# The low weight parts of a mixer layer computed on GpSimd instead of VectorE

## The diff under test

GpSimd gets a `split` of its own. After the first round's ten low parts in the mixer it makes the low parts of the next 26 slabs, the four of `w_out` included, in order; VectorE no longer makes these. For the second branch (`DIFF`) VectorE multiplies gate and branch output and counts `multiplied`, and GpSimd adds the product to `z_sb` and counts `merged`; the PSUM banks are released after the products. Before the first slabs of the next layer VectorE waits until GpSimd has made the last of its low parts. ScalarE, TensorE and the loads keep their programs.

```diff
+            def split(k):
+                if k >= TOTAL:
+                    return
+                slot, width = k % SLOTS, width_of(k)
+                pool.wait_ge(high_ready, k + 1)
+                pool.tensor_tensor(w_lo[:, slot, 0:width], raw[:, slot, 0:width], w_hi[:, slot, 0:width].bitcast(F32),
+                                   ALU.subtract).then_inc(low_ready, 1)
...
                 if kind == MIXER:
...
+                    s0 = first_slab[n]
+                    pool.wait_ge(low_ready, s0 + ROUND[0].stop + 4)
+                    for steps in ROUND[1:]:
+                        if branch_slab(DIFF, 1) in steps:
+                            for half in range(2):
+                                for tt in range(NT):
+                                    pool.wait_ge(merged, 4)
+                                    pool.wait_ge(multiplied, 2 * half + tt + 1)
+                                    y = z_sb[:, tt, half * 512:(half + 1) * 512]
+                                    pool.tensor_tensor(y, y, gates[:, tt, half * 512:(half + 1) * 512], ALU.add).then_inc(merged, 1)
+                        for d in steps:
+                            split(s0 + d + 4)
...
                                 if b == MOBA:
                                     nc.vector.tensor_tensor(y, gates[:, tt, at], src[tt][:], ALU.mult).then_inc(merged, 1)
+                                elif b == DIFF:
+                                    nc.vector.tensor_tensor(gates[:, tt, at], gates[:, tt, at], src[tt][:], ALU.mult).then_inc(multiplied, 1)
                                 else:
-                                    dve.wait_ge(merged, 4 * b)
+                                    dve.wait_ge(merged, 8)
                                     step(nc.vector.tensor_tensor(gates[:, tt, at], gates[:, tt, at], src[tt][:], ALU.mult))
                                     nc.vector.tensor_tensor(y, y, gates[:, tt, at], ALU.add).then_inc(merged, 1)
-                            dve.wait_ge(merged, 4 * b + 2 * half + 2)
+                            if b == DIFF:
+                                dve.wait_ge(multiplied, 2 * half + 2)
+                            else:
+                                dve.wait_ge(merged, 4 * b + 2 * half + 2)
                             nc.vector.engine_nop().then_inc(pair_read[tile % 2], 2)
...
-                        if u > 0:
-                            slabs(ROUND[u][:1])
                         if u + 1 < 3 * HEADS:
                             weights_of(u + 1)
-                        if u > 0:
-                            slabs(ROUND[u][1:])
...
-                    slabs(ROUND[3 * HEADS])
                     pair_out(3 * BC - 1, bank[7][:, 0:S])
                     for d in ROUND[-1]:
                         if ends(d) is not None:
                             tile_out(ends(d))
-                        split(s0 + d + 4)
                     evacuate_input(inputs_before(n) + 1, HALVES_FIRST)
+                    dve.wait_ge(low_ready, s0 + 36)
                     for d in range(KC // 2 - 2):
                         split(s0 + 32 + d + 4)
```

More of the change, by code:

```diff
@@ L184, in two_block_kernel @@
         gated = sem("gated")
+        multiplied = sem("multiplied")
         merged = sem("merged")
@@ L1212, in tiles @@
                                 tile_out(ends(d))
-                    def slabs(steps):
-                        for d in steps:
-                            split(s0 + d + 4)
                     for d in ROUND[0]:
```

## What the kernel has to compute

```python
h = x @ w_in                      # queries, keys, values of three branches, and the gates
o_m = moba_attention(...)         # 6 heads
o_d = diff_attention(...)         # 6 heads
o_s = stick_breaking_attention(...)  # 6 heads
gates = sigmoid(g + b_gate)
merged = (gates[:, :, 0] * (merge_heads(o_m) @ w_br_moba)
          + gates[:, :, 1] * (merge_heads(o_d) @ w_br_diff)
          + gates[:, :, 2] * (merge_heads(o_s) @ w_br_sb))
return merged @ w_out
```

## The kernel as it stood

| | |
|---|---|
| time, median of 3 runs | 1751.63 us (1751.37 to 1758.67) |
| the profiled execution's own time | 1758.67 us |
| its span | 1757.0 us |
| TensorE busy | 1683.7 us, 96% |
| VectorE busy | 971.9 us, 55% |
| ScalarE busy | 755.1 us, 43% |
| GpSimd busy | 44.3 us, 3% |

### Profiler output for the unedited kernel

The page is one execution under the profiler, slowest core; times in us unless marked ns, Lnnn a source line. Parts: engine busy times, 40 slices in busy tenths (PEclk is TensorE's granted clock), DMA queues, the critical chain, the costliest instruction groups (busy, mean ns, idle before and its releaser), DMA issues.

```text
span 1757.0 us, 21254 instructions
## 1 busy us (share of the span) xinstructions
PE 1683.7 (96%) x8310; PEld 1408.4 (80%) x8310; DVE 971.9 (55%) x1016; ACT 755.1 (43%) x914; POOL 44.3 (3%) x56
## 2 busy tenths in 40 slices
PE   7999999898799998999999999989999998999999
PEld 6888797776678886888799888878888887888887
DVE  5554557575565546554466655457555455555542
ACT  4554344545244433443334444336444344444431
POOL 1000100000010000000000000001000010000000
PEclk9999999998899999999999999999999988899999
DMA  9565563343356653665456565546565541036551
GB/s 289 170 212 192 173 205 115 96 146 135 127 168 190 218 186 109 219 196 184 158 180 192 168 191 199 184 157 206 177 195 190 168 167 43 1 96 206 180 188 48
DMA packets 226072, 290.88 MB, mean 166 GB/s; under 512 B 10516, under 2 KB 203728, under 8 KB 225872
## 3 DMA queue, kind: packets, MB, share of 16 engines
q1 hardware_dynamic: 226000, 289.87, 50.6%
HBM read 288.78 MB, written 1.05 MB: 165 GB/s over the span
## 4 chain that ended last, share of the span: by engine, by line
PE 90%; DVE 6%; ACT 2%; issue 1%; POOL 1%; DMA 0%; DVEq 0%; ACTq 0%
PE bank L1566 28%; PE bank L1568 27%; PE bank L1567 27%; DVE w_lo L974 2%; PE bank L1679 2%; PE bank L1991 1%; PE bank L1575 1%; PE bank L1966 1%; PE bank L1976 1%; DVE x_sb L995 1%; DVE xT_lo L980 1%; ACT w_hi L628 1%; ACT xT_hi L634 0%; PE bank L2006 0%; DVE xc_lo L1320 0%
## 5 line engine op out<-in xcount | busy, mean ns | idle before, releaser
L974 DVE TENSOR_TENSOR w_lo<-raw,w_hi 128x2048 fp32r<-128x2048 f32 x268 | 612.2, 2289 | 391.2 <-ACT w_hi L628 390.1
L628 ACT ACTIVATE w_hi<-raw 128x2048 fp32r<-128x2048 f32 x268 | 507.7, 1901 | 262.2 <-PE bank L1568 256.4
L1566 PE MATMUL bank<-w_hi,xT_lo 128*128 128x512 f32 (+1 forms) x1328 | 532.8, 401 | 30.1 <-DVE xT_lo L980 17.3
L1568 PE MATMUL bank<-w_hi,xT_hi 128*128 128x512 f32 (+1 forms) x1328 | 522.5, 393 | 0.0
L1567 PE MATMUL bank<-w_lo,xT_hi 128*128 128x512 f32 (+1 forms) x1328 | 521.9, 393 | 0.0
L1566 PEld LDWEIGHTS bank<-w_hi,xT_lo 128*128 128x128 f32 x1328 | 254.6, 192 | 84.9 <-DVE xT_lo L980 20.1
L1568 PEld LDWEIGHTS bank<-w_hi,xT_hi 128*128 128x128 f32 x1328 | 253.9, 191 | 53.9
L1567 PEld LDWEIGHTS bank<-w_lo,xT_hi 128*128 128x128 f32 x1328 | 254.7, 192 | 49.5
L1566 PE MATMUL bank<-w_hi,hT_lo 128*128 128x512 f32 x528 | 209.0, 396 | 0.0
L1568 PE MATMUL bank<-w_hi,hT_hi 128*128 128x512 f32 x528 | 208.4, 395 | 0.0
L1567 PE MATMUL bank<-w_lo,hT_hi 128*128 128x512 f32 x528 | 208.4, 395 | 0.0
(11 more groups left out here) (247 smaller groups left out, 1259.3 us busy)
## 6 DMA issues: line engine op xcount, KB each, us to landing
raw<-in_ffn_w_gate_up_dram SPq DMA_DIRECT2D x176, 512.0 KB, 4.7
raw<-in_ffn_w_down_dram SPq DMA_DIRECT2D x132, 512.0 KB, 4.2
raw<-in_ffn_w_gate_dram SPq DMA_DIRECT2D x44, 512.0 KB, 4.0
raw<-in_ffn_w_up_dram SPq DMA_DIRECT2D x44, 512.0 KB, 5.0
raw<-in_w_in_dram SPq DMA_DIRECT2D x44, 512.0 KB, 4.8
raw<-in_conv_w_in_dram SPq DMA_DIRECT2D x24, 512.0 KB, 4.5
raw<-in_kv_w_dram SPq DMA_DIRECT2D x12, 512.0 KB, 4.3
raw<-in_w_out_dram SPq DMA_DIRECT2D x8, 512.0 KB, 4.8
```

Source lines behind the costliest of these rows:

```text
L628: nc.scalar.activation(w_hi[:, slot, 0:width], raw[:, slot, 0:width], ACT.Copy).then_inc(high_ready, 1)
L974: nc.vector.tensor_tensor(w_lo[:, slot, 0:width], raw[:, slot, 0:width], w_hi[:, slot, 0:width].bitcast(F32), ALU.subtract).then_inc(low_r ...
L1566: nc.tensor.matmul(o, x_lo, wh, start=first, stop=False, skip_group_check=shared)
L1568: return nc.tensor.matmul(o, x_hi, wh, start=False, stop=last_one, skip_group_check=shared)
```

## Measured

The edit cost 0.61% of the run time.

The change made the kernel slower: 1764.44 us as the median of 4 runs (1763.92 to 1766.58), against 1754.78 us (1751.37 to 1758.67) for the kernel before, a ratio of 1.0061 with a 95% interval of 1.0042 to 1.0080 (the ratios here and below are estimated from the single runs, so they are not those of the two medians). The profiled execution before had lost time elsewhere (its granted clock was 0.96 from 1500 us on, that of the kernel after 1.00), so the cost is best read at the mixer's end. The end is marked by VectorE's first residual addition behind the mixer.

A forecast was written before the change was run, and what follows sets the result against it. TensorE sets the mixer's time, its visible waits going back to VectorE. Gains of 4.6 to 6, about 4 and 2 us make 11 to 12, less 2 for late slabs: net 10 us, 1751.6 to about 1741, range 1728 to 1757.

The forecast's parts named there:

- the two engines block each other: Rival in the mixer: VectorE's 17 later score chains each wait half a GpSimd split, 2.7 us; about 1788 us, chance 0.07.
- The gain at the mixer's end, 4.6 to 6 us: Mixer's end: without two VectorE splits ahead of the low input parts, TensorE resumes 4.6 to 6 us earlier.
- The gain of about 4 us on TensorE's wait for low weight parts: Mixer: of TensorE's 8.0 us of waits for low weight parts, about 4 should go.
- The gain of 2 us forecast behind the gating products: Mixer: of TensorE's 2.7 us wait for the release behind the gating products, 2 should go.
- GpSimd's rate: Mixer: at 5.39 us per 2048 columns, 26 splits take 132 us of about 200 us, so GpSimd keeps up on average.
- The estimate of 110 us: Mixer: the 26 GpSimd splits by the skill's 4497 ns for a two-input operation of this size.
- The rival in which two inputs double the 5.39 us: Mixer: 264 us of GpSimd splits on a 200 us stage, about 60 us more, 1810 us; no separate chance given.

## Afterwards

### Why the prediction was wrong

The prediction was 1741 us, about 10 us faster, with a range of 1728 to 1757 us; the time was 1764.44 us, outside the range and on the other side.

**The main cause.** A VectorE operation that reads two SBUF inputs, or scales an fp32 tensor from SBUF to SBUF, and that starts while a GpSimd split runs, does not finish until the split ends. The change laid 26 GpSimd splits of 3.5 to 4.6 us among VectorE's many short operations; seven groups of equal operations grew by 52.6 us in sum, a scaling of two values per partition from 170 to 2573 ns on average. TensorE's waits for attention weights rose from 1.2 to 16.7 us, all its waits from the mixer's start to its end from 27.0 to 39.0 us, and between the mixer's first round of splits and its end 11.8 us were lost. Two runs show that it is this and not the splits' lateness. With the splits cut in quarters, each slab took longer (5.31 against 4.63 us), but the kernel took 1745.7 us against 1752.09 for the kernel before in the same series. With the kernel before left whole and 26 unused GpSimd operations added at the same moments, it took 1779.75 us.

**The step that failed.** The prediction named this rival, that the two engines block each other, priced it at 1788 us, and gave it a chance of 0.07, because three VectorE splits ran from 216.00 to 224.22 us although GpSimd's operation is recorded until 219.42. It compared their end with the end that the record of GpSimd would demand, and did not compare their 8.22 us with three times a split alone, 3 x 2.29 = 6.87 us. In the timeline of the kernel before, the first of the three stands like this, and so does a split beside the same GpSimd operation at the program's start:

```profile
216.00 3.81 DVE L974 TENSOR_TENSOR w_lo<-raw,w_hi 128x2048 fp32r<-128x2048 f32 x1 [1.00 <-ACT w_hi L628]
```
```profile
8.26 5.38 POOL L606 TENSOR_SCALAR x_sb<-x_sb 128x2048 f32<-128x2048 f32 x1 [4.23 <-PE bank L1575]
10.68 3.37 DVE L974 TENSOR_TENSOR w_lo<-raw,w_hi 128x2048 fp32r<-128x2048 f32 x1 [1.16 <-ACT w_hi L628]
```

The first took 3.81 us against 2.29: it was held for 1.52 us. In the kernel after, GpSimd's operation was not running at that place, and the three splits took 6.70 us. GpSimd's record of 5.39 us is longer than the hold, since VectorE was free 3.5 us after its start (216.00 + 1.52 - 214.03). The split at 10.68 us was held for 1.08 us and so was free at 11.76 us, again 3.5 us after GpSimd's start, and one at 494.61 us, which took 3.36 us beside GpSimd's operation from 492.17 us, gives 3.5 us too. So the row that was read as evidence against blocking was evidence for it. The Trainium skill (SBUF — State Buffer, section "SBUF: two separate sides") says that VectorE and GpSimd share a pair of ports, that a VectorE operation with two SBUF inputs or in a two-port mode and a GpSimd operation that reads SBUF exclude each other for the whole instruction, and that the loser waits. The prediction named this and held that the trace did not bear it out. The trace of the kernel after agrees with it: the additions with two SBUF inputs took 4.0 to 4.4 us beside GpSimd's splits, the products with one input in PSUM 0.68 us.

**The gain at the mixer's end, 4.6 to 6 us, did not come.** The prediction expected it from two 2.29 us splits that no longer stand ahead of the low input parts. They went from VectorE, but three additions of the merged sum then took 3.5 us more each (10.5 us), and TensorE's wait for the low input parts at the mixer's end rose from 7.6 to 10.2 us. With the splits cut in quarters it fell to 4.2 us, a gain of 3.4 us: the mechanism was right, behind a cost that was left out. The kernel with the quarters was 6.4 us faster than the one before, where 10 us were forecast.

**The gain of about 4 us on TensorE's wait for low weight parts was right in size:** the wait fell from 8.0 to 4.3 us. The gain of 2 us forecast behind the gating products was 1.4 us (2.7 to 1.3 us).

**GpSimd's rate was priced too high, with no harm.** The prediction took 132 us for the 26 splits from a one-input operation of 5.39 us; they took 113.3 us. The estimate of 110 us from the Trainium skill (GPSIMD Engine Reference, section 3.1: 4497 ns at 2048 columns) was nearer; measured, a split of 2048 columns took 4628 ns. The rival in which two inputs double the 5.39 us is refuted by the same measurement, and GpSimd was idle for 134.4 us in all ahead of its splits.

**What the blocking rival's own price missed.** It charged a half split, 2.7 us, at each of 17 score chains on the path, 46 us. VectorE's operations did grow by that size (52.6 us in seven groups), but only a part of it was on the path. TensorE's waits for the attention weights grew by 15.5 us, and the mixer by 11.8 us.

### What to carry to other kernels

Moving SBUF-to-SBUF work from VectorE to GpSimd is priced not by GpSimd's time alone but by what VectorE runs beside it: list VectorE's operations there that have two SBUF inputs or scale fp32 within SBUF, and charge each that is on the path with the rest of a GpSimd operation. Where the work is moved all the same, short GpSimd operations cut the price: here, with each split cut in four, the ratio to the kernel before was 0.9959 in place of 1.0061, though a slab took 0.7 us longer. To look for such a hold in a trace, compare an operation's duration beside the other engine with its duration alone, one operation at a time; a merged row or an end time hides it.

### What the runs showed of the hardware

- A hold is not a matter of size: a VectorE scaling of 2 fp32 values per partition, 170 ns alone, took 2573 ns on average over six heads, up to 4.53 us, beside splits of 4.6 us, while reciprocals, reductions and operations with a PSUM input beside the same splits kept their times.
- When GpSimd's operations follow each other without a gap, a waiting VectorE operation gets in between two of them: a multiplication that takes 0.29 us alone was held for one split, and the next, of 0.35 us, again for a whole one (9.10 us for the two).
- The hold goes both ways: in the kernel with 26 unused GpSimd operations, one of 2048 columns took 3.60 us by itself. Another began at 449.35 us, just behind a VectorE split (449.24 to 451.53 us), and took 5.64 us: it ended 3.46 us after that split.
- The hold can be shorter than GpSimd's recorded time: beside a scaling of 2048 columns that is recorded with 5.38 to 5.39 us, VectorE was free 3.5 us after its start, at three places of one trace.
